# Norms, loads and stores placed across stage ends in a two-layer decoder step, and the sample tile's state products set between its numerators

**Profile.** One profiled execution on the slowest core, in us unless ns is written; L12 is line 12 of the kernel. 1 busy time (PEld: TensorE's weight loads), 2 busy tenths in 40 slices (PEclk: granted clock), 3 DMA queues, 4 the chain that ended last, 5 costly groups with the idle time before them and its releaser, 6 DMA issues. The chain is left out here.

```text
span 4201.7 us, 49863 instructions
## 1 busy us (share of the span) xinstructions
PE 3705.8 (88%) x17208; PEld 2789.5 (66%) x17208; DVE 2486.1 (59%) x5436; ACT 991.9 (24%) x2782; POOL 1505.6 (36%) x1332
## 2 busy tenths in 40 slices
PE   9798967777999989989999689958999899899996
PEld 4477854445877767767777445536777677677775
DVE  0155542332698888865555523355988988745556
ACT  0133202221222255520000122211212455300000
POOL 0021113331054566655545100000335665655542
PEclk9899878887999989989999899979999899899998
DMA  3100058885498999999999574414788999999996
GB/s 134 44 14 19 26 144 236 225 243 167 168 356 296 363 401 416 416 404 364 400 398 394 209 252 164 158 41 162 286 318 343 402 416 417 396 380 380 395 405 233
DMA packets 366291, 1154.18 MB, mean 275 GB/s; under 512 B 33602, under 2 KB 157139, under 8 KB 338074
## 3 DMA queue, kind: packets, MB, share of 16 engines
q0 software_dynamic: 159920, 570.80, 35.7%
q1 hardware_dynamic: 180330, 511.00, 33.3%
q10 hardware_dynamic: 25792, 69.21, 4.4%
HBM read 1084.85 MB, written 61.52 MB: 273 GB/s over the span
## 5 line engine op out<-in xcount | busy, mean ns | idle before, releaser
L2095 POOL DMA_INDIRECT peer_ru<-in_u_rows,peer_expert x512 | 768.4, 1501 | 1639.9 <-DVE peer_dot L2411 803.1
L2178 PE MATMUL peer_bank<-peer_xT,peer_u 128*128 128x288 f32 x4096 | 1034.7, 410 | 0.0
L2178 PEld LDWEIGHTS peer_bank<-peer_xT,peer_u 128*128 128x128 f32 x4096 | 777.7, 193 | 206.8 <-issue 0.8
L2411 DVE CUSTOM_DVE_ANT_0 peer_ru<-peer_ru,x 128x1024 f32<-128x1024 f32 x512 | 626.0, 1223 | 466.2 <-PE peer_bank L2233 424.4
L2401 DVE SCALAR_TENSOR_TENSOR y<-peer_rv,peer_weight,y 128x1024 f32<-128x1024 f32 x512 | 658.5, 1286 | 87.5 <-issue 52.8
L2103 POOL DMA_INDIRECT peer_rv<-in_v_rows,peer_expert x512 | 526.1, 1028 | 231.3 <-issue 145.7
L2233 PE MATMUL peer_bank<-peer_u 128*128 128x288 f32 x1408 | 354.0, 413 | 27.6 <-DMA peer_u<-in_v 27.6
L2255 ACT ACTIVATE peer_act_g<-peer_dot 128x1 f32<-128x1 f32 x512 | 103.3, 202 | 1146.0 <-DVE peer_dot L2411 1139.4
L2233 PE MATMUL peer_bank<-region 128*128 128x288 f32 x1408 | 345.0, 406 | 0.0
L2233 PEld LDWEIGHTS peer_bank<-peer_u 128*128 128x128 f32 x1408 | 271.3, 194 | 108.6 <-DMA peer_u<-in_v 33.3
L2233 PEld LDWEIGHTS peer_bank<-region 128*128 128x128 f32 x1408 | 267.5, 190 | 73.9
(11 more groups left out here) (528 smaller groups left out, 4759.8 us busy)
## 6 DMA issues: line engine op xcount, KB each, us to landing
peer_u<-in_uT SPq DMA_DIRECT2D x128, 1024.0 KB, 8.6
peer_u<-in_v SPq DMA_DIRECT2D x32, 2048.0 KB, 13.1
region<-in_v SPq DMA_DIRECT2D x32, 2048.0 KB, 12.2
mlstm_w_in<-in_w_in_o SPq DMA_DIRECT2D x30, 1792.0 KB, 7.3
mla_vals<-in_cache_ckv POOLq DMA_DIRECT2D x256, 128.0 KB, 4.5
peer_held<-in_wq SPq DMA_DIRECT2D x16, 2048.0 KB, 8.9
mla_keys<-in_keysT SPq DMA_DIRECT2D x176, 144.0 KB, 4.7
scratch_early<-peer_hidden ACTq DMA_DIRECT2D x44, 576.0 KB, 9.8
```

Of the source, the lines that this page charges most:

```text
L2095: pool.indirect_dma_start(ru[:, n % U_ROWS, :], None, u_rows, bass.IndirectOffsetOnAxis(ap=expert[:, T, k:k + 1], axis=0)).then_inc(ru_in[ ...
L2178: mm = mmul(bank[:, UNIT_BANKS[i], 0:TD], u[:, h % URING, i % 2, k, :], xT[:, k, :], start=k == 0, stop=k == KD - 1)
L2411: V.tensor_tensor_reduce(r, r, x[:, T, :], 1.0, 0.0, ALU.mult, ALU.add, dot[:, n:n + 1]).then_inc(dot_ok, 1)
```

**Starting point.**

- median of 3 runs: 4216.13 us (4207.17 to 4224.51)
- profiled execution, its own time: 4204.34 us
- its span: 4201.7 us
- TensorE busy (matmul): 3705.8 us, 88%
- VectorE busy: 2486.1 us, 59%
- GpSimd / ScalarE busy: 1505.6 us, 36% / 991.9 us, 24%
- DMA moved: 1154.18 MB, mean 275 GB/s
- mixer 0, first product to last row norm: 1052.20 to 2380.49 us
- linear mixer, first turn to last norm: 2381.70 to 2853.27 us
- mixer 1, first turn to last row norm: 2854.53 to 4191.35 us

**Task.**

```
layer 0:  rwkv_mla_mixer   (RWKV-7 heads beside latent attention)     then peer
layer 1:  mlstm_mixer      (matrix memory, 8 heads, qk 64, v 128)     then peer

mlstm, per chunk and head:
    num   = w_inter * (c @ q) + att @ v            att = exp(d - mt) * (q . k)
    h     = num / max(|den|, exp(-mt))
    c_new = dec * c + sum_j w_state[j] v[j] k[j]   (n likewise)
peer, per row:
    q = x @ wq;  top 16 of each half's scores, top 16 of their sums -> 128 experts of 16384
    y = sum over the row's experts of gelu(x . u[e]) * gate[e] * v[e]
```

**Modification.** Seven edits, most of them at the ends of stages:

1. The 100 picks are spread over the first 240 sums (`ROWS_END`) instead of 256.
2. The norm of tiles 0 and 1 stands between the last 16 sums; after the last sum only tiles 2 to 4 are left. ScalarE's root comes in two parts.
3. `held` is one buffer for both mixers and for the linear mixer's ring (`ring` is `held`). Mixer 0 loads the first two chunks of `w_in_o` behind its last `v` load; the linear mixer loads the first `wq` block of mixer 1 behind its sample states.
4. In `peer_mix` the `wq` loads stand ahead of the sub-keys, and TensorE waits for the sub-keys after its first query product.
5. The sample tile goes pair by pair: numerators, then state products, with a second spread buffer `wide_k`; the ageing and sums of the states stand one pair later, those of the last pair behind the tile's output. The state products use banks 1, 2 and 0 (so the last fillers no longer wait for the states).
6. Mixer 1 stores each tile of `y` as it is normed.
7. The two `shift` stores stand at the end of the attention stage; the stage `store` is gone.

```diff
-                sp.wait_ge(stores, 32)
+                sp.dma_start(O["shift"][0:1, :], A["x0"][SEQ - 1:SEQ, :]).then_inc(stores, 16)
+                sp.dma_start(O["shift"][1:1 + NB, :], A["x0"][SEQ:, :].rearrange("(b s) d -> b s d", s=SEG)[:, NS, :]).then_inc(stores, 16)
+                sp.wait_ge(stores, 64)
...
+ROWS_END = (NGRP - 2) * KD
...
-    sums = NGRP * KD
-    return at | {("sum", m): (m + 1) * left // sums - m * left // sums for m in range(sums)}
+    return at | {("sum", m): (m + 1) * left // ROWS_END - m * left // ROWS_END if m < ROWS_END else 0 for m in range(NGRP * KD)}
...
-                for i in range(2):
+                for i in range(first_wq, 2):
                     load_wq(i)
+                sp.dma_start(kT[:, 0, :], k1T_dram).then_inc(k_in, 16)
+                sp.dma_start(kT[:, 1, :], k2T_dram).then_inc(k_in, 16)
...
+                if w_next is not None:
+                    wn = w_next.rearrange("(k p) n -> p k n", p=P)
+                    for i, (a, m) in enumerate(O_CHUNKS[0:2]):
+                        sp.dma_start(next_w[:, i, :, 0:m], wn[:, :, a:a + m]).then_inc(next_in, 16)
+                    sp.wait_ge(next_in, 32)
+                if y_out is not None:
+                    for t in range(TILES):
+                        sp.wait_ge(normed, t + 1)
+                        sp.dma_start(y_out[t * P:(t + 1) * P, :], x[:, t, :]).then_inc(y_sent, 16)
+                    sp.wait_ge(y_sent, 16 * TILES)
...
-                pe.wait_ge(k_in, 32)
                 for i in range(2):
                     pe.wait_ge(kept_t[i], 2)
                 queries(0, xg)
+                pe.wait_ge(k_in, 32)
...
+                rows_of = lambda t: y[:, t, :] if t in GTS else bank[:, ROW_BANKS[t - DTS[0]]:ROW_BANKS[t - DTS[0]] + 2, :].rearrange("p a b -> p (a b)")
+
+                def variances(tiles):
+                    for t in tiles:
+                        if t in DTS:
+                            dve.wait_ge(rows_t, t - DTS[0] + 1)
+                        for i in range(2):
+                            ins = V.bn_stats(stats[:, t, i, :], rows_of(t)[:, i * 512:(i + 1) * 512])
+                        ch(ins)
+                        ins = V.bn_aggr(mv[:, 0, t, :], stats[:, t, :, :])
+                    ch(ins)
+                    at = slice(tiles[0], tiles[-1] + 1)
+                    V.tensor_scalar(mv[:, 0, at, 1], mv[:, 0, at, 1], 1e-5, None, ALU.add).then_inc(variance, 1)
+
+                def deviations(i):
+                    at = slice(0, len(GTS)) if i == 0 else slice(len(GTS), TILES)
+                    dve.wait_ge(root, i + 1)
+                    ch(V.reciprocal(mv[:, 3, at, 0], mv[:, 1, at, 0]))
+
+                def centre(t):
+                    dve.wait_ge(norm_in, 32)
+                    stt(out=x[:, t, :], in0=rows_of(t), scalar=mv[:, 0, t, 0:1], in1=gain, op0=ALU.subtract, op1=ALU.mult).then_inc(centred, 1)
+
+                def scale(t):
+                    dve.wait_ge(centred, t + 1)
+                    stt(out=x[:, t, :], in0=x[:, t, :], scalar=mv[:, 3, t, 0:1], in1=shift, op0=ALU.mult, op1=ALU.add).then_inc(normed, 1)
...
                         take_rows(("sum", m))
+                        if m == ROWS_END:
+                            for n in range(len(PICKS) - LAG, len(PICKS)):
+                                add_row(n)
+                            dve.wait_ge(row_used, len(PICKS))
+                            variances(GTS)
+                        if m == ROWS_END + 4:
+                            deviations(0)
+                        if m in (ROWS_END + 5, ROWS_END + 6):
+                            centre(m - ROWS_END - 5)
+                            scale(m - ROWS_END - 5)
+                variances(DTS)
+                centre(DTS[0])
+                deviations(1)
+                for t in DTS:
+                    if t < SAMP:
+                        centre(t + 1)
+                    scale(t)
...
-                load_w(0)
-                load_w(1)
...
                 sp.dma_start(Ss, A["cn_s"]).then_inc(ss_in, 16)
+                sp.dma_start(ring[:, HELD - GI * D:HELD].rearrange("p (k n) -> p k n", k=KD), A["wq1"].rearrange("(k p) n -> p k n", p=P)[:, :, 0:512]).then_inc(wq_in, 16)
...
+                def sample_tile(t):
+                    pe.wait_ge(dsel_ok, 1)
                     pe.wait_ge(att_tk, 3 * (t + 1))
+                    mmul(bank[:, 0, 64:64 + NB * H], C["ones"], dsel[:, :, :].rearrange("p a b -> p (a b)"), start=True, stop=True).then_inc(dcol, 1)
...
-                        mm.then_inc(stp, 1)
+                        sample_numerators(p)
+                        sample_states(p)
...
-                pe.wait_ge(ss_ok, 1)
...
+                def age_states(p):
+                    for g in range(2):
+                        half = slice(g * 64, (g + 1) * 64)
+                        ins = tt(Ss[half, :, p, :], Ss[half, :, p, :], dec[half, :, 2 * p + g:2 * p + g + 1].to_broadcast([64, NB, VA]), ALU.mult)
+                    ch(ins)
+
+                def add_states(p):
+                    dve.wait_ge(stp, SAMP + p + 1)
+                    for b, n, c, at in ((0, 2, 3, 1), (6, 1, 2, 0)):
+                        s4 = Ss[:, b:b + n * c, p, :].rearrange("p (a c) x -> p a c x", c=c)
+                        ins = tt(s4, s4, bank[:, at:at + n, 0:c * VA].rearrange("p a (c x) -> p a c x", x=VA), ALU.add)
+                    ins.then_inc(ss_ok, 1)
...
+                        tt(dsel[:, :, :], mid(ex[:, 3, :], NB), last(C["newest"], H), ALU.mult).then_inc(dsel_ok, 1)
                         dve.wait_ge(att_tk, 3 * (t + 1))
                         for p in range(PAIRS):
                             if p:
                                 dve.wait_ge(spread_used, p)
                             tt(big[:, :, :], mid(qpT[:, p, :], NSEG), C["seg_of_col"].rearrange("p (c x) -> p c x", x=P), ALU.mult).then_inc(spread, 1)
+                            if p:
+                                age_states(p - 1)
+                                add_states(p - 1)
+                            else:
+                                dve.wait_ge(dcol, 1)
+                                ch(V.tensor_copy(flat(dec[:, :, :]), bank[:, 0, 64:64 + NB * H]))
+                            tt(wide_k[:, :, :], mid(kw[:, p * P:(p + 1) * P], NSEG), last(C["seg_of_row"], P), ALU.mult).then_inc(spread, 1)
                         norm_factors(t - 1)
...
                     dve.wait_ge(mix_ok, t + 1)
+                    if not one:
+                        age_states(PAIRS - 1)
+                        add_states(PAIRS - 1)
```

156 lines of the change are left out of this document (48 added, 108 removed).

**Effect.** Change in run time: -1.1%.

The changed kernel takes 4164.82 us (median of four runs, 4156.02 to 4179.98), the kernel before it beside it 4215.57. The ratio is 0.989, 95% interval [0.9872, 0.9908]: 50.7 us faster, where 46.6 were forecast. The profiled execution took 4179.98 us, the longest of the four, with a span of 4178.3; that of before was short for its kernel. The two spans therefore differ by 23.4 us only, and the comparison has to go stage by stage.

The account below looks back on a forecast made before the run. The prediction took the span as a chain of stages, each with another limit. Its terms, -24 + 10 - 17 - 4.6 - 5 - 6 = -46.6 us, took a median of 4216.1 to 4169.5 us, range 4148 to 4196.

Parts of the forecast that it names:

- norms of tiles 0 and 1: Tail of each mixer: three statistics and six passes left after the last sum; -12.0 us per mixer, -24 in all.
- picks in 240 sums: Sums of both mixers: more gathered bytes per group, uncovered in groups 10 to 29; +5 us per mixer, +10 in all.
- sample tile: Linear mixer's sample tile: pair-by-pair order shortens the 44.7 us path; -17 us, bounds -12 to -19.
- start of the linear mixer: First products start when the turned tiles are copied, not after a load; -4.6 us (-3 to -5.5).
- start of mixer 1: Of 5.79 us waiting for weights about 0.7 goes to the last copy; -5 us (-3 to -5.8).
- store of `y`: End of the span: only one 0.5 MB tile left to store after the last pass; -6 us (-2.5 to -7.2).
- sub-keys behind `wq`: Mixer starts: sub-keys are wanted one product later, so nothing; a microsecond or two if that cover failed.
- Rival 1: Sums of both mixers: the added bytes pay in full, +22 us instead of +10, so 4181; chance 0.14.
- rival 2: Sums of both mixers: SP's loads keep their half of the queues, 0 instead of +10, so 4159; chance 0.08.
- Rival 5: Sums, groups 10 to 29: gathered rows come late, delaying VectorE and then TensorE; about 4290; chance 0.03.
- Rival 3: Sample tile: TensorE stays at the lower clock throughout, -12 us instead of -17, so 4174.5; chance 0.07.
- rival 4: Linear mixer and mixer 1 starts: another load ends the wait, 9.6 us are lost, so 4179; chance 0.04.

Follow-up runs that it names:

- run 3: Changed kernel with the old sample tile back (all numerators, then all state products, one spread buffer): 4184.98 us, ratio 0.9935 to the kernel before.
- run 4: Changed kernel with the `w_in_o` and `wq` preloads and the split store of `y` undone: 4181.33 us, ratio 0.9927 to the kernel before.
- run 2: Changed kernel with all five tiles normed after the last sum and picks over all 256 sums: 4181.49 us, ratio 0.9923 to the kernel before.
- run 8: Changed kernel with late norms, picks over all 256 sums, and the preloads and split store of `y` undone: 4184.17 us, ratio 0.9929 to the kernel before.
- run 12: Second execution of run 2's kernel, run once, with late norms and picks over all 256 sums: 4163.78 us.

**Why the prediction was right, step by step.**

| step | forecast | measured (stage lengths) |
|---|---|---|
| norms of tiles 0 and 1 | -24 | -23.5 |
| picks in 240 sums | +10 | +11.6 |
| sample tile | -17 | -20.1 |
| start of the linear mixer | -4.6 | -4.5 |
| start of mixer 1 | -5 | -4.9 to -5.1 |
| store of `y` | -6 | -6.3 |
| sub-keys behind `wq` | 0 | -0.8 to -1.6 |

The measured column sums to about -49. The medians beside each other differ by 50.7, 51.8 and 43.2 us in the three comparisons of the changed kernel. No single profile shows the whole sum: from the attention's end to the span's end it is 3160.6 us before and 3125.3, 3119.4 and 3121.8 after, 35 to 41 less. Of the rest, 4.3 us are the sums of that one profile of before, which lie under the mean used below; the others lie in stretches that no edit was to change, mixer 1's stretch to its first sum above all, and are no more than their scatter.

*Norms.* The tail in both mixers is 11.7 or 11.8 us shorter, against 12.0. The wrong signs named for it, a late weighing or VectorE waiting for gathered rows in the last groups, did not show.

*Picks.* Five profiled executions with the picks over 240 sums (the three of the changed kernel, runs 3 and 4) have sums of 525.1 to 529.7 us in mixer 0 (mean 527.2) and 525.2 to 529.4 in mixer 1 (526.8). Four with the picks over 256 (before, runs 2, 8 and 12) have means of 520.8 and 521.6. So the edit costs 6.4 and 5.2 us. Rival 1, which let the bytes pay in full, wanted 11 per mixer, and rival 2 wanted none. The half was chosen between the two bounds and not worked out, so that it came within 2 us is in part luck; the runs with other placements support that less than the full price is paid: from 33.3 picks to 40 in front, 6.7 picks leave groups 10 to 29 and the sums fall from 527.9 to 517.9 (means), 1.5 us a pick where 1.05 MB at 403 GB/s would be 2.6 (net of some 3 us of waits that the first ten groups then have); with 24 in front a pick more there costs 2.1. The step of it that was missing is the clock: the loss was worked out as waiting time alone, and of the 6.8 us in the profiled mixer 1 3.0 are slow products after the waits. The forecast that the waits would be 3 to 5 us in four groups held on the average: in the changed kernel's three executions they are 17.9 to 20.9 us a mixer (13.1 and 14.3 before), over five lots of four groups. Single waits reach 5.8 us, past the 5 that was named as a wrong sign; one of 4.98 stood in the kernel before. Rival 5 did not come: in the window 4002:4067 rows land in 10.7 and 11.2 us, where they took 10.3 and 10.9.

Behind rival 2 stood the rule of the Trainium skill (DMA: Bandwidth & Descriptors, Queues, rings and completion order) on the engines going round their queues; read as a half for each of two busy queues, it is not borne out. With 24 picks in front SP's loads were 7 to 9 us late ahead of every fourth group, and their queue, q1, had 46.5% of the DMA time beside 55.2% for the gathers (window 3860:3990):

```profile
q0 software_dynamic: 7728, 28.15, 55.2%
q1 hardware_dynamic: 7299, 23.94, 46.5%
```

In the same window q1 had 50.3% in the changed kernel and 54.9% with 48, so the even shares of the earlier trace rows are one case and no fixed half. In packets, by which the rule counts, the two are nearly even here (7728 and 7299), so the rule itself is not refuted.

*Sample tile.* The forecast's terms were 27.3 us and the stretch takes 24.6. The 2 us allowed for hand-overs do not exist, since TensorE is ready 1.0 to 1.4 us before VectorE in each round, and a round is 5.98 us instead of 6.3, as VectorE's operations start up to 0.1 us before the last one's recorded end. The bound of -19 was therefore too tight. Rival 3, the lower clock, did not come: only the first numerators (3.81 us) and part of the first state product (2.63) ran below the upper level. The Trainium skill's rule behind it (TensorE: Matmul & The Clock Gate, HAM oscillation) that idle gaps bring the slow clock back fits run 3 in its direction, where TensorE idles 2.8 to 3.1 us between products and they take 2.93 and 3.71 us; with gaps of 1.0 to 1.4 us here they stay at 1.98.

*Starts and store.* They came as worked out, and run 4 shows that they pass on, so rival 4 falls. At mixer 1 the first product stands 4.4 us behind the first turn, a little over the 4 named. The span's end is 4.0 us behind the last pass, within the 4 to 5 named. The Trainium skill's advice to batch (DMA: Bandwidth & Descriptors, Bandwidth) spoke against the split store, and by the prediction's estimate from that page's fit the edit would have brought 4 us; the end is 6.3 us shorter. What the batched store costs stands in run 4: 9.2 us behind the last pass, so the split itself brings 5.2, and the other 1.1 come from the end of the stage `store`.

*What was put at nothing.* The sub-keys behind `wq` are worth about a microsecond at mixer 0's start, where TensorE waits 4.34 us for `wq` instead of 6.33. What the moved `shift` stores cost at the attention's end could not be told from the scatter there and was not tried alone.

**What to carry to other kernels.**

Where transfers set the pace in one stretch and leave time in the one before, what counts is where the bytes are issued: moving 6.7 of 100 picks from groups 10 to 29 into the first ten brought 19 us, more than a third of what the whole change brought. But the room is filled to a point. Here the gathers got one pick through every 4.0 us: one every 3.9 us kept the rows ahead of VectorE, one every 3.5 cost a short wait at the border, and one every 3.2 a wait of 20 to 21 us. An alternation of two engines that both must wait is worth breaking up even if little work leaves it: the same products, and all of VectorE's passes but the last pair's ageing and sums (2.47 and 1.36 us in rows 4), took 24.6 us instead of 44.7.

**What was not expected of the hardware.**

A wait of TensorE cost more than its length. In the changed kernel's mixer 1, after waits of 3.6 to 4.8 us, the next group of 64 products took 17.3 to 17.5 us instead of 15.79. The loss lies at the head of the group, where the granted clock is low. Behind the wait of 4.23 us (columns as above):

```profile
3859.63:3863.10 3.47, 3.47 (x8) 2.56 (x9) 0.00 (x0) 0.00 (x0) 0.00 (x0) 0.54 1.07 441
3863.10:3877.00 13.90, 13.90 (x59) 10.91 (x58) 8.68 (x13) 1.49 (x6) 7.49 (x6) 1.00 1.02 387
```

Over a longer stretch with such waits the granted clock is 0.98 or 0.93, where it is 1.00 without them. After 7 to 9 us, with 24 picks in front, a group took 17.9 to 18.2:

```profile
3866.31 18.15 PE L2253 MATMUL peer_bank<-peer_u 128*128 128x288 f32 x64 [9.12 <-DMA peer_u<-in_v]
3938.35 17.97 PE L2253 MATMUL peer_bank<-peer_u 128*128 128x288 f32 x64 [7.33 <-DMA peer_u<-in_v]
```

The price does not grow with the wait: it was 18.8 us after 4.60 in mixer 0 of the changed kernel, and 18.57 after the 20.99 with 48 picks. After shorter waits it went both ways: 15.79 after 2.69 us and 17.48 after 2.76, both in the kernel before. And the landing of a gathered row went on rising where the bytes no longer did. In the first ten groups of mixer 1 it was 5.7 and 6.5 us at 312 GB/s (24 picks), 9.0 and 9.5 at 385 (33.3 picks), 14.0 to 14.4 at 413 (40 picks) and 16.1 and 16.4 at the same 413 (48 picks).
